# First norm's scaling before the second conditioning group, halved loads, and a new count of early weight slots

## The diff under test

The scaling of the first norm stands ahead of quad 1 in the schedule, and for group 0 both halves of a scaling are done in its first unit. The four blocks of quad 1 are loaded as eight halves, all first halves first, and quad 1's first four k steps wait for the first halves alone. The first projection after a norm waits for each feature tile of the shifted prompt tokens in turn instead of for all eight, and the samples are announced before the copy `h_twice`, which has a semaphore of its own. The last modT goes behind the eight queries. The convolution's histories are set after the first scaling. Early weight slots are counted back from the first query block, so the last six early blocks lie in the six row buffers and the first three query blocks follow early blocks 49, 50 and 51 (before: 54, 55 and 56, which are blocks of quad 5).

```diff
-    start = [[("quad", 0, 0)], [("square", 0, 0)], [norm], [("quad", 0, 1)], [scale[0]], [("modT", 0, 0)], [scale[1]], [scale[2]], [scale[3]]]
+    start = [[("quad", 0, 0)], [("square", 0, 0)], [norm], [scale[0]], [("quad", 0, 1)], [("modT", 0, 0)], [scale[1]], [scale[2]], [scale[3]]]
...
-        start.append([unit] + {"scale1": [("quad", 0, 5)], "shift1": [("modT", 0, 3)]}.get(unit[0], []))
+        start.append([unit] + {"scale1": [("quad", 0, 5)]}.get(unit[0], []))
...
-    start += [[u] for u in queries[:4] + [("tok", 0, 0), key, queries[4], rest[0], rest[1], queries[5], rest[2], rest[3], queries[6], rest[4], queries[7]]]
+    start += [[u] for u in queries[:4] + [("tok", 0, 0), key, queries[4], rest[0], rest[1], queries[5], rest[2], rest[3], queries[6], rest[4], queries[7], ("modT", 0, 3)]]
...
+HALVED = tuple(BLOCK_NO["ada", 0, m] for m in range(4, 8))
...
 def weight_slot(n):
 
-    return n % (NW + NROW) if n < EARLY else n % NW
+    return (n - EARLY) % (NW + NROW if n < EARLY else NW)
...
+                if n in HALVED:
+
+                    src, dst = src[:, KT * WB // 2:], dst[:, KT * WB // 2:]
                 sp.dma_start(dst, src).then_inc(weight_in[weight_slot(n)], 16)
 
             for n in range(len(BLOCKS)):
+                if n == HALVED[0]:
+                    for m in HALVED:
+                        sp.dma_start(weight_place(m)[:, 0:KT * WB // 2], A["w_ada"][m][:, 0:KT * WB // 2]).then_inc(half_in, 16)
                 load_weights(n)
...
                 for k in range(KT):
+                    if m == 1 and k == 0:
+                        pe.wait_ge(half_in, 16 * 4)
+                    if k == (KT // 2 if m == 1 else 0):
+                        for q in range(4):
+                            block_of(("ada", 0, 4 * m + q))
...
                     m = 2 * g + (kind == "q") + 1
-                    pe.wait_ge(h_prompt, KT * m)
                     pe.wait_ge(h_sample, m)
...
                 for k in range(KT):
+                    if kind in ("xb", "q") and c == 0:
+                        pe.wait_ge(h_prompt, KT * (m - 1) + k + 1)
                     ins = nc.tensor.matmul(bank[:, 0:n], w[:, k, j * P:(j + 1) * P], src[:, k, :], start=k == 0, stop=k == KT - 1)
...
-                four = slice(4 * half, 4 * half + 4)
-                mark(V.tensor_tensor(h[:, four, :], x[:, four, :], r, ALU.mult), h_scaled, 2 * m + half + 1)
+                for part in ((0, 1), ())[half] if g == 0 else (half,):
+                    four = slice(4 * part, 4 * part + 4)
+                    mark(V.tensor_tensor(h[:, four, :], x[:, four, :], r, ALU.mult), h_scaled, 2 * m + part + 1)
...
                     link(V.tensor_tensor(hs, hs, over_time(mod_t[:, 24 * which:24 * which + 8, 0:SB]), ALU.add))
+                    dve.sem_inc(h_sample, 1)
                     if which:
                         twice = h[:, :, 0:NS].rearrange("p k (o n) -> p k o n", o=1).broadcast_to([P, KT, 2, NS])
-                        link(V.tensor_copy(h_twice.rearrange("p k (o n) -> p k o n", o=2), twice))
-                    dve.sem_inc(h_sample, 1)
+                        V.tensor_copy(h_twice.rearrange("p k (o n) -> p k o n", o=2), twice).then_inc(twice_done, 1)
+                        dve.wait_ge(twice_done, 1)
...
-                    if b == 0:
-                        conv_histories()
...
                     scale(g, b, int(kind == "scale1"))
+                    if (kind, g, b) == ("scale1", 0, 0):
+                        conv_histories()
```

More of the change, by code:

```diff
@@ L306 @@
 EARLY = BLOCK_NO["q", 0, 0]
+HALVED = tuple(BLOCK_NO["ada", 0, m] for m in range(4, 8))
+assert HALVED == (4, 5, 6, 7)
 def weight_slot(n):
-    return n % (NW + NROW) if n < EARLY else n % NW
+    return (n - EARLY) % (NW + NROW if n < EARLY else NW)
 def held_before(n):
@@ L456, in sq_cols @@
             return sq_rows[:, 0:KT * tokens(t)].rearrange("p (k n) -> p k n", k=KT)
-        const_in, c_in, state_in = (sem(x) for x in ("const_in", "c_in", "state_in"))
+        const_in, c_in, state_in, half_in, twice_done = (sem(x) for x in ("const_in", "c_in", "state_in", "half_in", "twice_done"))
         x_in = [sem(f"x_in{g}") for g in range(2)]
@@ L621, in quad @@
                     pe.wait_ge(ones_done, 1)
-                four = [block_of(("ada", 0, 4 * m + q)).rearrange("p (k n) -> p k n", k=KT) for q in range(4)]
+                blocks = [BLOCK_NO["ada", 0, 4 * m + q] for q in range(4)]
+                four = [weight_place(n).rearrange("p (k n) -> p k n", k=KT) for n in blocks]
                 bank = begin(("quad", 0, m))
                 for k in range(KT):
+                    if m == 1 and k == 0:
[3 more added lines that the diff above has]
+                            block_of(("ada", 0, 4 * m + q))
                     for q in range(4):
@@ L714, in token_rows @@
                         pe.wait_ge(h_sample, m)
+                        if t == 0:
+                            pe.wait_ge(twice_done, 1)
                     for j in range(4):
```

## The program it belongs to

```python
mod = jax.nn.silu(c) @ w_ada[l] + b_ada[l]
sh1, sc1, g1, sh2, sc2, g2 = jnp.split(mod, 6, axis=-1)
h = modulate(rmsnorm(x, norm1[l]), sh1, sc1)          # h * (1 + sc1) + sh1
mix, pb, cb, lh = mixer_block(h, ...)                 # starts with h @ w_in
x = x + g1[:, None, :] * mix
h = modulate(rmsnorm(x, norm2[l]), sh2, sc2)
x = x + g2[:, None, :] * peer_block(h, w_q[l], ...)   # q = h @ w_q, scores, top 16, u and v rows of the experts
y = rmsnorm(x, final_norm)
```

## The kernel as it stood

| what | before |
|---|---|
| median of three runs | 1962.76 us (1961.73 to 1968.12) |
| the profiled execution, its span | 1957.55 us, 1955.7 us |
| first gather of expert rows issued | 274.60 us |
| TensorE matmul busy, 0 to 26 us | 9.11 of 26 us |
| TensorE matmul busy, 60 to 240 us | 173.79 of 180 us, DMA share 0.62 |
| DMA share, 275 to 460 us and 460 to 930 us | 0.94 and 0.93 |
| conditioning matmul (L626), all 192 | 20.9 us busy, 14.6 us idle before them, most of it for the loads of w_ada |

### Its profile

One profiled execution on the slowest core, in us unless ns is written; L12 is line 12 of the kernel. 1 busy time (PEld: TensorE's weight loads), 2 busy tenths in 40 slices (PEclk: granted clock), 3 DMA queues, 4 the chain that ended last, 5 costly groups with the idle time before them and its releaser, 6 DMA issues.

```text
span 1955.7 us, 21414 instructions
## 1 busy us (share of the span) xinstructions
PE 1470.1 (75%) x7588; PEld 1160.5 (59%) x7588; DVE 1247.8 (64%) x2847; ACT 1090.4 (56%) x2075; POOL 705.6 (36%) x582
## 2 busy tenths in 40 slices
PE   5899977999798997969877566665666555566666
PEld 4799976677565654546656555555555455555554
DVE  3540347568789678875766666676666666676544
ACT  2511037655773432355666666676767667666665
POOL 0000013233233434442344444444544344444463
PEclk8999989999998998979989777677666777777766
DMA  9866369899898999998999999999999999999996
GB/s 394 329 265 219 119 259 392 321 397 398 324 377 339 404 395 358 401 373 344 391 415 414 408 417 415 416 412 409 420 415 419 415 417 399 402 413 422 418 421 267
DMA packets 108091, 730.15 MB, mean 373 GB/s; under 512 B 12624, under 2 KB 17232, under 8 KB 20304
## 3 DMA queue, kind: packets, MB, share of 16 engines
q0 software_dynamic: 82944, 604.02, 75.8%
q1 hardware_dynamic: 23888, 123.69, 16.4%
q10 hardware_dynamic: 1152, 1.07, 0.2%
HBM read 725.68 MB, written 3.06 MB: 373 GB/s over the span
## 4 chain that ended last, share of the span: by engine, by line
DMA 38%; PE 32%; DVE 15%; ACT 9%; issue 4%; POOL 2%; SPq 0%; DVEq 0%; POOLq 0%
DMA t_uv_rows<-in_expert_uv,t_arena 28%; PE bank L673 20%; PE v_sum L757 10%; DMA t_uv_rows<-in_expert_uv,t_idx 8%; DVE t_uv_rows L1336 6%; ACT t_uv_rows L924 4%; POOL t_uv_rows L581 2%; DVE t_uv_rows L1347 1%; ACT t_wts L918 1%; DMA t_uv_rows<-in_w_ada 1%; PE bank L626 1%; ACT t_gelus L916 1%; DMA t_weights<-in_w_q 1%; PE bank L698 1%; DVE t_arena L1124 0%
## 5 line engine op out<-in xcount | busy, mean ns | idle before, releaser
L757 PE MATMUL v_sum<-t_ident,t_uv_rows 128*128 128x128 f32 x4160 | 724.4, 339 | 426.3 <-ACT t_uv_rows L924 382.3
L757 PEld LDWEIGHTS v_sum<-t_ident,t_uv_rows 128*128 128x128 f32 x4160 | 615.6, 176 | 548.1 <-ACT t_uv_rows L924 475.1
L1336 DVE CUSTOM_DVE_ANT_0 t_uv_rows<-t_uv_rows,t_arena 128x1024 f32<-128x1024 f32 x384 | 468.5, 1226 | 331.7 <-DMA t_uv_rows<-in_expert_uv,t_arena 325.4
L581 POOL DMA_INDIRECT t_uv_rows<-in_expert_uv,t_arena x384 | 463.1, 1206 | 527.4 <-PE v_sum L757 494.2
L924 ACT ACTIVATE t_uv_rows<-t_uv_rows,t_wts 128x1024 f32<-128x1024 f32 x520 | 597.4, 1149 | 16.9
L673 PE MATMUL bank<-t_arena,t_weights 128*128 128x384 f32 (+1 forms) x1792 | 528.6, 453 | 17.0 <-issue 14.3
L581 POOL DMA_INDIRECT t_uv_rows<-in_expert_uv,t_idx x192 | 241.9, 1260 | 697.0 <-DVEq L1325 279.6
L916 ACT ACTIVATE t_gelus<-t_dots 128x1 f32<-128x1 f32 x576 | 114.5, 199 | 584.5 <-DVE t_dots L1336 583.9
L673 PEld LDWEIGHTS bank<-t_arena,t_weights 128*128 128x128 f32 x1792 | 333.0, 197 | 177.8 <-issue 28.7
L1336 DVE CUSTOM_DVE_ANT_0 t_uv_rows<-t_uv_rows,t_tok 128x1024 f32<-128x1024 f32 x192 | 232.2, 1224 | 144.6 <-DMA t_uv_rows<-in_expert_uv,t_idx 142.4
L673 PE MATMUL bank<-t_arena,t_uv_rows 128*128 128x192 f32 x768 | 130.8, 334 | 6.7 <-ACT t_arena L830 5.8
(11 more groups left out here) (192 smaller groups left out, 884.7 us busy)
## 6 DMA issues: line engine op xcount, KB each, us to landing
t_weights<-in_w_in SPq DMA_DIRECT2D x25, 1024.0 KB, 8.8
t_weights<-in_w_q SPq DMA_DIRECT2D x16, 1024.0 KB, 7.4
t_uv_rows<-in_w_in SPq DMA_DIRECT2D x15, 1024.0 KB, 10.8
t_weights<-in_w_ada SPq DMA_DIRECT2D x12, 1024.0 KB, 6.2
t_uv_rows<-in_w_ada SPq DMA_DIRECT2D x12, 1024.0 KB, 11.9
t_weights<-in_w_branch_b SPq DMA_DIRECT2D x6, 1024.0 KB, 7.8
t_uv_rows<-in_expert_uv,t_arena POOLq DMA_INDIRECT x384, 9.7
t_weights<-in_w_branch_a SPq DMA_DIRECT2D x5, 1024.0 KB, 8.9
```

Of the source, the lines that this page charges most:

```text
L581: pool.indirect_dma_start(out=row(r), out_offset=None, in_=A["expert_uv"], in_offset=bass.IndirectOffsetOnAxis(ap=idx_of(t)[:, n:n + 1], a ...
L757: ins = nc.tensor.matmul(v_sum[:, k * P:(k + 1) * P], v[:, k * P:(k + 1) * P], ident[:, :], is_transpose=True, start=r == of_tile[0] and k ...
L1336: V.tensor_tensor_reduce(out=u, in0=u, in1=h2_rows(t), scale=1.0, scalar=0.0, op0=ALU.mult, op1=ALU.add, accum_out=dots[:, col(r)]).then_i ...
```

## Timing with the edit

Faster: a run takes 1.4% less time than it did.

The kernel after takes 1933.82 us (median of four runs, 1929.35 to 1944.98) against 1962.47 us before (median of four): ratio 0.9856, 95% interval 0.9811 to 0.9902, so 28.7 us less where 10 us less was forecast. The profiled execution took 1929.35 us, its span 1927.5 us. Both profiled executions lie some 5 us under their medians, and they differ by 28.2 us, about as the medians do; a single difference between them, in one stretch, can still be off by some microseconds.

The account below looks back on a forecast made before the run. The prediction took TensorE to bound the stretch between start and queries, and DMA the expert stage. 6 to 7 us at the start and some 2.8 at the queries gave 1962.8 - 10 = 1952.8 us, 8 times in 10 between 1948 and 1959.

Parts of the forecast that it names:

- where the expert stage is bound: Expert stage: bound by DMA (share 0.99), same bytes to move, so an earlier start should reach the end nearly whole.
- The start: Group 0, before the first projection: it begins at 32 to 33 us instead of 38.81, 6 to 7 us saved.
- the load: Quad 1's blocks: first halves land about five microseconds before the whole, so quad 1 ends near 29 us instead of 31.76.
- the first shift: Before group 0's first projection: only this shift still stands ahead, reciprocal and both scalings having moved into the load wait.
- The queries: Before group 0's queries: the query block is there early, samples are ready at 247.23 us, queries start some 2.8 us earlier.
- microsecond or two: Group 0's first projection: finding a warmer TensorE, it may add a gain of this size.
- The carry to the end: From group 0's start through the expert stage: a start earlier by 9 to 10 us reaches the end nearly whole.
- The slower case: Between 275 and 930 us: shifted interleaving opens new waits over 15 us, time about 1970 us; slower had chance 0.04.

## Afterwards

### Why the prediction was right about the start and far too small in the whole

**The main cause, shown by two runs.** 16 of the 28.7 us come from one line that the forecast had counted for the first token group only. The wait "for each feature tile in turn instead of for all eight" holds for both groups, and in group 1 (the 384 prompt tokens) it stands in the expert stage, at the first projection and at the first query. With that edit alone in the kernel before, it took 1946.53 us (16.0 us less, ratio 0.9917, 0.9883 to 0.995); with group 1 alone waiting for all eight again in the kernel after, it took 1950.56 us (16.7 us more, and 12.0 us under the kernel before: what all the other edits, on group 0's start, are worth). The trace has two steps, of 6.3 and 7.8 us: gather 24 is issued 16.1 us earlier than before where gather 20 was 9.8 us earlier, and gather 174 26.6 us earlier where gather 172 was 18.8.

**The step that failed: where the expert stage is bound.** The prediction let the whole expert stage be bound by DMA, from the DMA share of 0.99 between 930 and 1955 us, and so put group 1's waits at nothing. It did say that DMA is not saturated between 275 and 930 us, but drew from it only a way to a slower time. From 340 to 472 us the chain of waits before goes through TensorE, products of 5.16 us in turn with sums of 1.75 us, and DMA had a share of 0.93; in group 1's first projection it had 0.35. The table by windows has these two stretches before, and the same two after, of the product its second half (window, us, busy of PE, PEld, DVE, ACT, POOL, granted clock, DMA share, GB/s):

```profile
340.00:472.00 132.00, 125.56 (x597) 87.19 (x598) 89.53 (x283) 75.78 (x141) 36.74 (x36) 0.96 0.93 370
346.40:354.10 7.70, 7.66 (x18) 4.33 (x19) 7.21 (x23) 4.51 (x8) 0.00 (x0) 0.70 0.35 145
...
326.00:457.00 131.00, 128.13 (x619) 89.87 (x620) 93.11 (x291) 79.04 (x147) 41.78 (x37) 0.99 0.98 389
335.10:338.10 3.00, 2.93 (x11) 1.78 (x12) 1.39 (x4) 2.94 (x7) 0.00 (x0) 1.00 1.02 423
```

There a pause of TensorE is lost for good: the expert rows' buffers come free only through sums that stand behind the waiting product, and the gathers' longest wait for a sum shrank from 13.87 to 7.6 us at the first projection and from 13.93 to 7.17 at the first query.

**What one such place is worth.** In the kernel before, group 1's first projection began when all eight shifts were done (346.33 us) and ended at 354.13: 7.8 us later. In the kernel after the last shift ended at 334.42 + 2.49 = 336.91 us and the product at 338.02: 1.1 us. Of the 6.7 us between, 7.69 - 5.16 = 2.5 are the lower clock that the product met after the pause (mean granted clock 0.70 before; 1.00 in both halves after; 5.16 is the same product elsewhere), and 5.16 - 1.1 = 4.1 are work that now runs before or between the shifts. The two are not independent. With the early half thrown away and computed again the kernel took 1947.44 us, the product 7.08 us at a mean clock of 0.76, after a pause of 4.04 us. That run shows that early work which is thrown away does not bring the gain; since the clock fell there too, the shares of kept work and of a full clock are not shown and stay a reading of the lengths.

**The start: mechanism right, 4.8 us instead of 6 to 7.** The first projection was forecast at 32 to 33 us and began at 33.99 (before 38.81). Mis-sized was the load: the prediction let quad 1, the second group of four weight blocks of the conditioning product, end near 29 us, because the second halves would land when the whole had landed before, at 26.24. They landed at 27.94, and quad 1 ended at 30.04. All three profiles with halves have the last byte at 27.7 to 27.9 us, the two with whole blocks at 26.2 to 26.4. The second error is small: not the first shift but VectorE's two operations for the samples, 1.4 us, stand last. The Trainium skill, "Perfetto Trace Analysis", section DMA Optimizations, says that splitting DMAs may let some work start sooner, and may complete the whole sooner where the DMA engines are generally idle. The trace agrees with the first part (quad 1's first half ran from 23.30 us on), and the DMA engines were not idle here (share 0.93 from 0 to 26 us in both kernels): the last byte came 1.7 us later. Some of the 4.8 us is luck of the two executions: in another profile with the old start, that of the kernel with group 1's waits alone, quad 1 took 3.69 us at a granted clock of 1.00 instead of 5.38 at 0.68, and the first projection began at 37.28 us; in the two others with the new start it began at 35.28 and 33.73 us. So the saving lies between 2.0 and 5.1 us.

**The queries: right, and the clock came on top.** Some 2.8 us were forecast from the wait for the first query block, the copy for doubled samples and the last transposition leaving the path; from the norm's product to the first query it became 2.7 us less (8.51 to 5.83). The "microsecond or two" of a warmer TensorE did not come at the first projection, where the first four products took 13.46 us against 13.12, and did come at the queries: 10.64 us against 13.32 at a granted clock of 1.00 against 0.80. With group 1's waits put back, which changes nothing before this point, they took 12.32 us, so this gain too varies from execution to execution. Together the first gather came 9.7 us earlier in this pair; over the two profiles with the old start (272.38 and 274.60 us) and the three with the new (264.63 to 265.99) it is 6.4 to 10.0 us.

**The carry to the end: right.** With group 1's waits put back the lead was 8.6 us at the first gather and 8.5 at the last one. The slower case that was named, new waits of over 15 us between gathers and late weight blocks, did not come: the longest wait of a gather for a row buffer between 264 and 930 us was 9.4 us in the kernel after.

**A hump that does not last.** In the profile of the kernel after, the lead also grows away from both places, from 16.1 us at gather 24 to 20.9 at gather 140, and is back at 18.8 at gather 172. With group 1's waits put back it goes from 8.6 to 11.9 and back to 8.4, with these waits alone from 8.8 to 12.2 and back to 9.5. All are counted from the one profile of the kernel before, so most of the hump is probably a slow stretch of that execution; no run settles it. What is left of it in the kernel after, 2.7 us, stays open.

### What to carry to other kernels

When a helper's wait is loosened, list all its call sites and price each in its own stage: here the site that the change was drawn for gave 12 us together with all the other edits, and the two other sites of the same line gave 16. Read what binds each stage from the chain of waits of that stage; a DMA share of 0.99 later on says nothing about a stretch where TensorE walks a fixed order. And a first product behind elementwise work should wait for its inputs one by one, above all where the queue behind it frees buffers for someone else.

### What the runs showed of the hardware that was not expected

A pause of 2.36 us between the halves of a product left TensorE's granted clock at 1.00, and the second half took 2.85 us. With the early half thrown away, a pause of 4.04 us at the same place was followed by a mean of 0.76 and a product of 7.08 us instead of 5.16; the clock was still 1.00 in the pause and 0.53 in the first half of the product. The length of the pause alone does not tell what follows: before quad 1, a pause of 2.72 us was followed by a mean of 0.68 in the kernel before, and one of 3.86 us by 1.00 in the kernel with group 1's waits alone. The Trainium skill, "TensorE: Matmul & The Clock Gate", section What's actually happening, names two levels, 1.2 GHz when idle and 2.4 GHz when busy. The rows agree: in the kernel before the granted clock was 0.50, the lower level, in the 6.55 us pause ahead of group 1's first projection, and that product took 7.69 us at a mean of 0.70 against 5.16 us at 1.00, about the inverse ratio.

With eight halves instead of four blocks the load of quad 1 ended 1.3 to 1.7 us later, at the same DMA share of 0.93, with 373 GB/s before and 364 after from 0 to 26 us. The blocks' slots changed with it, and no run separates the two.
